# Down products two steps behind the gate products, and one sum product for the norm

**Profiler page.** The page is one execution under the profiler, slowest core; times in us unless marked ns, Lnnn a source line. Parts: engine busy times, 40 slices in busy tenths (PEclk is TensorE's granted clock), DMA queues, the critical chain, the costliest instruction groups (busy, mean ns, idle before and its releaser), DMA issues. The chain is left out here.

```text
span 2182.3 us, 36360 instructions
## 1 busy us (share of the span) xinstructions
PE 2090.2 (96%) x14178; PEld 1886.6 (86%) x14192; DVE 1474.8 (68%) x2184; ACT 1130.6 (52%) x1582; POOL 26.1 (1%) x34
## 2 busy tenths in 40 slices
PE   7999999999999999999999989999999989999998
PEld 7999898999999988789998877788777758878876
DVE  5665675665666655576664457788987466988895
ACT  4433533534434345563433345667775465777774
POOL 1000000000000020000000000000000000000000
PEclk9999999999999999999999979999999999999999
DMA  9555222655555534335554512688984514888891
GB/s 316 193 179 173 97 86 90 231 173 173 174 173 173 184 109 134 136 117 191 192 194 127 167 39 99 229 310 326 369 302 184 212 40 155 305 321 317 327 364 40
DMA packets 246646, 421.09 MB, mean 193 GB/s; under 512 B 7716, under 2 KB 135104, under 8 KB 246432
## 3 DMA queue, kind: packets, MB, share of 16 engines
q1 hardware_dynamic: 245632, 418.09, 54.8%
q0 software_dynamic: 544, 1.62, 0.2%
q10 hardware_dynamic: 384, 0.21, 0.1%
HBM read 416.70 MB, written 1.05 MB: 191 GB/s over the span
## 5 line engine op out<-in xcount | busy, mean ns | idle before, releaser
L631 PE MATMUL banks<-x_hi,w_hi 128*128 128x256 f32 x1360 | 385.8, 284 | 0.0
L632 PE MATMUL banks<-x_lo,w_hi 128*128 128x256 f32 x1360 | 384.9, 283 | 0.0
L633 PE MATMUL banks<-x_hi,w_lo 128*128 128x256 f32 x1360 | 384.9, 283 | 0.0
L3072 DVE TENSOR_TENSOR w_lo<-weight_ring,w_hi 128x1024 fp32r<-128x1024 f32 x256 | 300.3, 1220 | 22.2 <-ACT w_hi L2905 14.0
L577 ACT ACTIVATE w_hi<-weight_ring 128x1024 fp32r<-128x1024 f32 x87 | 91.9, 1056 | 418.9 <-PE banks L633 418.8
L1034 DVE TENSOR_TENSOR pieces<-weight_ring,pieces 128x512 fp32r<-128x512 f32 (+2 forms) x245 | 167.6, 690 | 161.9 <-ACT pieces L1023 160.6
L2905 ACT ACTIVATE w_hi<-weight_ring 128x1024 fp32r<-128x1024 f32 x256 | 258.9, 1055 | 28.8 <-PE banks L2772 28.8
L593 DVE TENSOR_TENSOR w_lo<-weight_ring,w_hi 128x1024 fp32r<-128x1024 f32 x88 | 107.7, 1224 | 242.1 <-ACT w_hi L577 242.1
L1023 ACT ACTIVATE pieces<-weight_ring 128x512 fp32r<-128x512 f32 (+2 forms) x245 | 152.4, 628 | 212.2 <-PE banks L970 212.1
L631 PEld LDWEIGHTS banks<-x_hi,w_hi 128*128 128x128 f32 x1360 | 261.1, 192 | 0.2
L632 PEld LDWEIGHTS banks<-x_lo,w_hi 128*128 128x128 f32 x1360 | 261.1, 192 | 0.1
(11 more groups left out here) (387 smaller groups left out, 4179.8 us busy)
## 6 DMA issues: line engine op xcount, KB each, us to landing
weight_ring<-in_ffn_w_in SPq DMA_DIRECT2D x88, 1024.0 KB, 7.5
weight_ring<-in_moe_w_gate SPq DMA_DIRECT2D x64, 1024.0 KB, 6.1
weight_ring<-in_moe_w_up SPq DMA_DIRECT2D x64, 1024.0 KB, 8.9
weight_ring<-in_moe_w_down SPq DMA_DIRECT2D x48, 1024.0 KB, 11.4
weight_ring<-in_ffn_w_out SPq DMA_DIRECT2D x44, 1024.0 KB, 9.7
weight_ring<-in_moe_w_down SPq DMA_DIRECT2D x8, 2048.0 KB, 10.0
weight_ring<-in_hg_w_in SPq DMA_DIRECT2D x12, 1024.0 KB, 8.1
weight_ring<-in_fox_w_in SPq DMA_DIRECT2D x12, 1024.0 KB, 8.5
```

The source lines that it names most:

```text
L631: pe.matmul(out, w_hi, m_hi, start=start, stop=False, skip_group_check=True)
L632: pe.matmul(out, w_hi, m_lo, start=False, stop=False, skip_group_check=True)
L633: return pe.matmul(out, w_lo, m_hi, start=False, stop=stop, skip_group_check=True)
L3072: dve.tensor_tensor(self.gate_up_piece(s, p, self.w_lo), self.gate_up_piece(s, p), self.gate_up_piece(s, p, self.w_hi.bitcast(F32)), ALU.s ...
```

**Timings so far.**

| | before |
|---|---|
| median of 3 runs | 2183.94 us (2183.35 to 2188.76) |
| the profiled execution | 2184.11 us, its span 2182.3 us |
| busy TensorE / VectorE / ScalarE | 2090.2 / 1474.8 / 1130.6 us |
| mean granted TensorE clock | 0.985 |
| sum products of the four feed-forwards (L704) | 64 instructions, median 379 ns |
| fourth feed-forward: from the squares on ScalarE to the gate products of step 2 | 967.91 to 984.98 us |

**Reference program.**

```python
def rmsnorm(x, g):
    x32 = x.astype(jnp.float32)
    y = x32 * lax.rsqrt(jnp.mean(x32 * x32, axis=-1, keepdims=True) + EPS)
    return (y * g.astype(jnp.float32)).astype(x.dtype)

def swiglu(h, w_in, w_out):
    gate, up = jnp.split(h @ w_in, 2, axis=-1)
    return (jax.nn.silu(gate) * up) @ w_out
...
    for layer in range(DEPTH):              # DEPTH = 2, D_FF = 2816
        x = x + 0.5 * swiglu(rmsnorm(x, norm_g[layer, 0]), ffn_w_in[layer, 0], ffn_w_out[layer, 0])
        hn = rmsnorm(x, norm_g[layer, 1])
        ...                                 # HGRN2 in layer 0, forgetting attention in layer 1
        x = x + 0.5 * swiglu(rmsnorm(x, norm_g[layer, 2]), ffn_w_in[layer, 1], ffn_w_out[layer, 1])
```

**Patch.** The down products now trail the gate products by two steps. TensorE runs the gate products of steps 0 and 1, and then, in each turn, the gate products of step j+2 and the down products of step j; two down products stand at the end. The split of the weights is cut in two (`act_split_gu`, `act_split_out`), the down weights of a step being split in that step, after the gate weights of two steps on. The gate products wait for the previous use of their bank (`gu_normed`) in place of `h_ready`. In the later three feed-forwards VectorE adds the eight tiles of squares to one (`dve_squares`), and a single sum product stands between the two halves of the gate products of step 1. Where one feed-forward follows another directly, both its first gate splits are made in the last steps of the one before.

```diff
     def pe_gate_up(self, pe, b, base):
+
         k = self.k
         pe.wait_ge(k.gu_lo, base + 1)
-        pe.wait_ge(k.h_ready, base + 1)
+        pe.wait_ge(k.gu_normed, base * 2 - 2)
...
+    def pe_second(self, pe):
+
+        k = self.k
+        pe.wait_ge(k.gu_lo, self.j0 + 2)
+        if self.j0:
+            pe.wait_ge(k.gu_normed, 2 * self.j0)
+        for part in range(2):
+            for kk in range(KD):
+                last = self.pe_half(pe, 1, part, kk)
+            if self.j0 and part == 0:
+                pe.wait_ge(k.norm_added, self.ffn)
+                pe.matmul(self.ring_bank(2)[:, 0:T], k.ones, k.sq[:, 0], start=True, stop=True).then_inc(k.norm_sum, 1)
         last.then_inc(k.gu_ready, 1)
...
-        self.pe_sums(pe)
...
-        turns, rest = divmod(self.steps - 1, 2)
+        self.pe_second(pe)
+        turns = (self.steps - 2) // 2
         with pe.Fori(0, turns) as i:
             for t in range(2):
-                self.pe_gate_up(pe, (t + 1) % 2, i * 2 + (self.j0 + t + 1))
-                self.pe_down(pe, t % 2, i * 2 + (self.j0 + t))
+                self.pe_gate_up(pe, t, i * 2 + (self.j0 + t + 2))
+                self.pe_down(pe, t, i * 2 + (self.j0 + t))
...
     def act(self, act):
...
+            if not self.follows_ffn:
+                self.act_split_gu(act, 1, self.j0 + 1, 0)
+            self.act_squares(act)
+            self.act_std(act)
         with act.Fori(0, self.turns) as i:
             for t in range(self.body):
                 self.act_silu(act, t, i * self.body + (self.j0 + t))
-                self.act_split(act, t + 2, i * self.body + (self.j0 + t + 2), self.fill_more(i))
+                self.act_split_gu(act, t + 2, i * self.body + (self.j0 + t + 2), self.fill_more(i))
+                self.act_split_out(act, t, i * self.body + (self.j0 + t))
...
-    def dve_step(self, dve, j, base):
+    def dve_step(self, dve, j, base, split):
 
         self.dve_normed(dve, j, base)
-        self.dve_split_out(dve, j + 1, base + 1)
+        if split:
+            split.dve_split_gu(dve, j + 2 if split is self else j + 2 - self.steps, base + 2)
         self.dve_hidden(dve, j, base)
-        self.dve_release(dve, j + 1, base + 1)
+        self.dve_split_out(dve, j, base)
+        self.dve_release(dve, j, base)
+
+    def dve_squares(self, dve):
+
+        k, seq = self.k, self.k.dve_seq
+        dve.wait_ge(k.norm_sq, 4 * self.norm + 4)
+        for n in (4, 2):
+            seq.inc(dve.tensor_tensor(k.sq[:, 0:n], k.sq[:, 0:n], k.sq[:, n:2 * n], ALU.add))
+            seq.wait(dve)
+        dve.tensor_tensor(k.sq[:, 0], k.sq[:, 0], k.sq[:, 1], ALU.add).then_inc(k.norm_added, 1)
```

More of the change, by code:

```diff
@@ L265, in __init__ @@
         self.norm_sum, self.norm_std = s("norm_sum"), s("norm_std")
+        self.norm_added = s("norm_added")
         self.piece_hi, self.piece_lo, self.piece_used = s("piece_hi"), s("piece_lo"), s("piece_used")
@@ L550, in act_first_rest @@
         act.activation(self.first_tile(k.w_hi, 1), self.first_tile(None, 1), ACT.Copy).then_inc(k.gu_hi, 1)
-        act.wait_ge(k.out_used, 1)
-        raw = k.ring.slot(self.fills[0])[:, 4096:4096 + D]
-        act.activation(k.w_hi[:, 0, 2048:3072], raw, ACT.Copy).then_inc(k.out_hi, 1)
     def dve_first_gate(self, dve):
@@ L565, in dve_first_rest, with act_split_gu @@
                           ALU.subtract).then_inc(k.gu_lo, 1)
-        self.dve_split_out(dve, 0, 0)
-    def act_split(self, act, j, base, more):
+    def act_split_gu(self, act, j, base, more):
         k, n = self.k, self.fills[j // 2]
@@ L575, in act_split, with act_split_out @@
                        ACT.Copy).then_inc(k.gu_hi, 1)
+    def act_split_out(self, act, j, base):
+        k, b, jj = self.k, j % 2, j % 2
+        raw = k.ring.slot(self.fills[j // 2])
         act.wait_ge(k.out_used, base + 1)
@@ L650, in pe_gate_up @@
                 last = self.pe_half(pe, b, part, kk)
+        last.then_inc(k.gu_ready, 1)
+    def pe_second(self, pe):
[9 more added lines that the diff above has]
+                pe.matmul(self.ring_bank(2)[:, 0:T], k.ones, k.sq[:, 0], start=True, stop=True).then_inc(k.norm_sum, 1)
         last.then_inc(k.gu_ready, 1)
@@ L722, in pe @@
             self.pe_very_first(pe)
-        turns, rest = divmod(self.steps - 1, 2)
+        self.pe_second(pe)
+        turns = (self.steps - 2) // 2
         with pe.Fori(0, turns) as i:
             for t in range(2):
-                self.pe_gate_up(pe, (t + 1) % 2, i * 2 + (self.j0 + t + 1))
-                self.pe_down(pe, t % 2, i * 2 + (self.j0 + t))
-        for j in range(2 * turns, self.steps - 1):
-            self.pe_gate_up(pe, (j + 1) % 2, self.j0 + j + 1)
+                self.pe_gate_up(pe, t, i * 2 + (self.j0 + t + 2))
+                self.pe_down(pe, t, i * 2 + (self.j0 + t))
+        for j in range(2 * turns, self.steps - 2):
+            self.pe_gate_up(pe, j % 2, self.j0 + j + 2)
             self.pe_down(pe, j % 2, self.j0 + j)
         pe.wait_ge(k.norm_std, self.ffn + 1)
-        self.pe_down(pe, (self.steps - 1) % 2, self.j0 + self.steps - 1)
+        for j in (self.steps - 2, self.steps - 1):
+            self.pe_down(pe, j % 2, self.j0 + j)
     def gain(self, kk):
@@ L773, in act @@
     def act(self, act):
-        if self.j0:
-            self.act_split(act, 0, self.j0, 0)
-        else:
+        if not self.j0:
             act.wait_ge(self.k.zero_ready, 1)
             act.activation(self.k.root_of_zero[:], self.k.zeros[:, 0:1], ACT.Sqrt)
+        elif not self.follows_ffn:
+            self.act_split_gu(act, 0, self.j0, 0)
         self.act_input(act)
[L780 to L784, removed]
+        if not self.j0:
             self.act_first_rest(act)
             self.act_std(act)
-            self.act_split(act, 1, self.j0 + 1, 0)
+            self.act_split_gu(act, 1, 1, 0)
+        else:
+            if not self.follows_ffn:
+                self.act_split_gu(act, 1, self.j0 + 1, 0)
+            self.act_squares(act)
+            self.act_std(act)
         with act.Fori(0, self.turns) as i:
@@ L790, in act @@
                 self.act_silu(act, t, i * self.body + (self.j0 + t))
-                self.act_split(act, t + 2, i * self.body + (self.j0 + t + 2), self.fill_more(i))
-        for j in range(self.turns * self.body, self.steps - 2):
+                self.act_split_gu(act, t + 2, i * self.body + (self.j0 + t + 2), self.fill_more(i))
+                self.act_split_out(act, t, i * self.body + (self.j0 + t))
+        for j in range(self.turns * self.body, self.steps):
             self.act_silu(act, j, self.j0 + j)
-            self.act_split(act, j + 2, self.j0 + j + 2, 0)
-        for j in (self.steps - 2, self.steps - 1):
-            self.act_silu(act, j, self.j0 + j)
+            if j + 2 < self.steps:
+                self.act_split_gu(act, j + 2, self.j0 + j + 2, 0)
+            elif self.following:
+                self.following.act_split_gu(act, j + 2 - self.steps, self.j0 + j + 2, 0)
+            self.act_split_out(act, j, self.j0 + j)
     def dve_root(self, dve):
@@ L813, in dve @@
         self.dve_input(dve)
[L814 to L818, removed]
+        if not self.j0:
             self.dve_first_rest(dve)
             self.dve_root(dve)
-            self.dve_split_gu(dve, 1, self.j0 + 1)
+            self.dve_split_gu(dve, 1, 1)
+        else:
+            if not self.follows_ffn:
+                self.dve_split_gu(dve, 1, self.j0 + 1)
+            self.dve_squares(dve)
+            self.dve_root(dve)
         with dve.Fori(0, self.turns) as i:
             for t in range(self.body):
[L824 to L834, removed]
+                self.dve_step(dve, t, i * self.body + (self.j0 + t), self)
+        for j in range(self.turns * self.body, self.steps):
+            self.dve_step(dve, j, self.j0 + j, self if j + 2 < self.steps else self.following)
         dve.wait_ge(k.out_used, self.j0 + self.steps + 2)
```

**Forecast.** TensorE was taken to bound the kernel where the change acts. Terms of -8.8, -1.0 and +14.7 made about +5 us, plus 3.5 us for the clock: 2192.5 us, 8 times in 10 between 2185 and 2199.

**Outcome.** The kernel now needs 0.66% more time.

The changed kernel takes 2200.81 us (median of 4 runs, 2199.62 to 2201.83), the kernel before 2184.27 us beside it: a ratio of 1.0066 with a 95% interval of 1.0051 to 1.0081. It is slower, by 16.5 us in the medians and by 15.1 us in the spans of the two profiled executions (2197.4 against 2182.3 us). The time lies 1.8 us above the top of the range that was given.

A forecast was written before the change was run, and what follows sets the result against it.

The forecast's parts named there:

- The main cause: At three later feed-forward starts, step 2's gate products wait for their weight split; TensorE idles about 4.9 us each, 14.7 us.
- The sum of squares: At three later feed-forward starts, two sum instructions remain of 16, saving 2.9 us each, 8.8 us in all.
- The steady state: In the feed-forwards TensorE is busy 179.93 of 180 us, so a longer lag hides nothing it waits for.
- VectorE's additions: Adding the squares lies before the sum, under the first half of step 1, and should cost nothing.
- the clock: Behind gaps at three starts the granted clock may fall, about 1.7 us each; 3.5 us added for a good chance.
- only the starts of the three later feed-forwards change: Across the feed-forwards, the change acts at those three starts alone; no cost was put elsewhere.
- Freeing ScalarE earlier: At two starts, splitting the first down weights later frees ScalarE before the input tiles, a gain of 0.5 us each.

**Why the prediction was right in kind and too low.**

The prediction said that the change would make the kernel slower, since the gate products of step 2 would wait at three starts, and put the time at 2192.5 us; it came to 2200.81 us, twice the loss.

**The main cause, foreseen and shown.** The weight split that the gate products of step 2 need stands behind SiLU of step 0, and that behind the norm's root. With the down products of step 0 moved behind those gate products, TensorE has nothing to do in the meantime. The prediction put the gaps at 4.9 us each; they measured 4.8, 4.9 and 4.8. With that one split moved ahead of the root, and the rest of the change kept, they shrank to 0.7 us each and the kernel took 2183.93 us, a ratio of 1.0004 (0.9989 to 1.0018) to the kernel before: within that interval the whole loss was gone.

**The sum of squares, priced right and not gained.** Fourteen of sixteen instructions went at each start, 2.9 us. But the root is what the start hangs on, and it began 3.65 us after the gate products of step 0 before and 3.51 us after. What TensorE was spared there it spent waiting: with the eight sums put back and only the lag kept, the later feed-forwards took as long as with the full change, within 0.5 us (187.60 against 187.90 us in the third). It is gained only where nothing holds the start up: with that split moved ahead of the root, the third and fourth took 181.64 us, against 183.90 and 183.91 before the change. The prediction counted 8.8 us of gain and 14.7 us of loss as two terms; they were one chain. Its balance was right all the same, because it took the gap at the length that it has with the short sum.

**The steady state.** That the longer lag would hide nothing, TensorE being always busy there, holds: between the starts neither trace shows a wait of TensorE in the feed-forwards, but for the end of the second. With the split moved ahead of the root, the third feed-forward took 181.64 us, where 183.90 before, less 2.9 for the sums and plus a wait of 0.7, makes 181.7: the lag itself cost nothing there.

**VectorE's additions.** They were said to cost nothing; they ended about 1 us before the sum was issued.

**Step that was mis-sized: the clock.** From one stretch of the HGRN2 stage the prediction took 1.7 us for the slower clock behind one gap (1.5 us, if only the busy time is counted as here), and as a chance it added 3.5 us for three. All three gaps cost clock, 2.3, 2.0 and 1.7 us by the windows. Filling the gaps with products of zeros, which changed the clock and not the gaps' length, gave back 5.3 us in the three feed-forwards. The Trainium skill (page TensorE: Matmul & The Clock Gate, Part 1) says that the array's clock is halved to 1.2 GHz after idleness and released by activity; the trace agrees, with a granted clock of 0.54 and 0.61, near the lower level, in the 4 us behind the gap of the fourth feed-forward, and 1.00 after them.

**Two waits left out.** In the first feed-forward the gate products of step 2 now come ahead of step 0's down products, and the data of the second load were not there: TensorE waited 1.7 us. That wait is not a fixed price: in the traces of three other kernels with the same order there it was 0.5, 2.6 and 3.8 us, since TensorE came to it earlier or later while ScalarE could start on the loaded weights at 29.9 to 31.1 us in all of them. At the end of the second feed-forward the last down product waited 1.7 us, since VectorE first split gate weights of the next feed-forward. Both follow from the diff. That only the starts of the three later feed-forwards change is the step of the prediction that failed here.

**A gain that did not come.** Freeing ScalarE earlier, ahead of the input tiles, was estimated at 0.5 us at two starts. ScalarE did get to the tiles earlier: 2.5 us before the first product of the fourth feed-forward, against 1.6 us in the kernel before. TensorE still waited 0.6 us at both. The profile names the input tile, but that was long done: in both kernels TensorE's first weight load there comes 0.07 us after VectorE has ended its half of the split of the first gate weights (977.89 and 977.96 us after, 966.18 and 966.25 before), and that half came no sooner.

Put right, the sum is -8.8 + 14.5 + 6.0 + 1.7 + 1.7 = +15.1 us; the profiled spans differ by 2197.4 - 2182.3 = 15.1 us. The exact fit is luck: the first feed-forward lost 2.4 us and not 1.7, and the HGRN2 stage, which the change does not touch, took 0.7 us less. The medians differ by 16.5 us.

**What to carry to other kernels.**

When products are reordered, list for the first few steps and the last one what each engine's instruction stream has ahead of the operand that is now needed sooner; a stream that was right for the old order holds the new one up, and moving one split, an instruction on each of two engines, was worth the whole difference here. Work removed from an engine ahead of a fixed chain of waits is not a gain unless it brings the chain's start forward or the chain no longer holds the engine up. And a gap on TensorE is to be priced with the slow clock behind it, which here added about 40% to three gaps of 4.8 us.

**What the runs showed of the hardware.**

Short gaps were enough to lose the clock. After waits of 1.9, 2.1 and 1.9 us (the kernel with the eight sums put back) the granted clock fell to 0.50 in one of the windows of 2 us that followed, at all three. After waits of 1.7 us (at the end of the second feed-forward in all four kernels with the new order, and in the first feed-forward of the changed kernel) it stayed at 1.00, and so it did after waits of 0.7 us (the kernel with the split moved ahead of the root). Why one short gap cost clock and another did not was not tried.

The clock also differs between executions of one program: in 23 runs of the kernel before its mean was 0.980 in the slowest (2193.17 us) and 0.989 in the fastest (2177.36 us). One place where it differs is a stage whose code is the same in all five kernels. In 820 to 960 us, within the forgetting attention, the granted clock was 0.96 before, 0.95 after, and 0.99, 1.00 and 0.99 in the three other kernels, and the stretch that holds that stage took 186.5 to 191.4 us, in one execution of each. Why it falls in some executions and not in others was not tried.
